# Splitting the first expert tile's head scoring between the mixer stage and the expert stage

## What was changed

The mixer scores only four of the first expert tile's eight heads (HEADS_AHEAD). The other four are scored in slots 2 to 45 of that tile in the expert stage, one query every four slots; the scoring of the next tile begins at slot 34 instead of 20 there, with a query every four slots instead of five. The softmax of the first tile is done in two halves. Mixer products go round over four PSUM banks (banks 0 to 3) instead of two, and wait for an older add.

```diff
+HEADS_AHEAD = 4
 class Scoring:
-    def exponentials(self, j):
+    def exponentials(self, heads):
-    def less_max(self):
+    def less_max(self, heads):
-    def softmax(self, j):
+    def softmax(self, j, heads):
 ...
 def mix_out(...):
-    BETWEEN = {2 * q - 4: q for q in range(FIRST, HALVES)}
+    UNITS = 2 * HEADS_AHEAD
+    BETWEEN = {2 * q - 4: q for q in range(FIRST, HALVES) if 2 * q - 4 <= UNITS}
+    bank_of = lambda q: q if q < 2 else (q - 2) % 4
+    gated_for = lambda q: 0 if q < 2 or q in (4, 5) else q - 1 if q < 4 else q - 3
 ...
                 def product(q):
-                    else:
-                        pe.wait_ge(gated, q - 1)
+                    elif gated_for(q):
+                        pe.wait_ge(gated, gated_for(q))
+                    if q >= 4:
+                        pe.wait_ge(copied, n_tiles)
                     for k in range(KD):
-                        last = nc.tensor.matmul(ps[:, q % 2, :], mixT[:, k, t * P:(t + 1) * P],
+                        last = nc.tensor.matmul(ps[:, bank_of(q), :], mixT[:, k, t * P:(t + 1) * P],
 ...
-                for m in range(HP + 1):          # tensor; scalar likewise
+                for m in range(UNITS + 1):
 ...
-                for h in range(PH):              # vector
+                for h in range(HEADS_AHEAD):
                     sc.pick(0, 2 * h)
                     sc.pick(0, 2 * h + 1)
                     sc.combine(h)
                     ...
                     if 2 + h < HALVES:
                         add(2 + h)
-                for q in range(2 + PH, HALVES):
+                sc.softmax(0, slice(0, HEADS_AHEAD))
+                for q in range(2 + HEADS_AHEAD, HALVES):
                     add(q)
-                sc.softmax(0)
 
 def peer(...):
-    Q_AT, Q_STEP = 20, 5
+    LATE = HP - 2 * HEADS_AHEAD
+    LATE_AT, LATE_STEP = 2, 4
+    q_step = lambda j: LATE_STEP if j == 1 else 5
+    q_at = lambda j: LATE_AT + LATE * LATE_STEP if j == 1 else 20
+    h_at = lambda j: q_at(j) - 9 if j == 1 else 8
+    late_pick = lambda n: LATE_AT + (n + 2) * LATE_STEP - 2
+    late_part = lambda h: late_pick(2 * (h - HEADS_AHEAD) + 1) + 3
 ...
+                    elif j == 0 and k >= HEADS_AHEAD * TOPK and k % (2 * TOPK) == 0:
+                        pool.wait_ge(sc.eid_ready, k // (2 * TOPK) - HEADS_AHEAD // 2 + 1)
 ...
+                def late_piece(k):               # vector
+                    n = unit_at(k, late_pick(0), LATE_STEP)
+                    if 0 <= n < LATE:
+                        sc.pick(0, 2 * HEADS_AHEAD + n)
+                    for h in range(HEADS_AHEAD, PH):
+                        at = k - late_part(h)
+                        if at == -1:
+                            sc.combine(h)
+                            ...
+                        elif h % 2 and 0 <= at < 6:
+                            step = (sc.place_of, sc.key_there, sc.key_number)[at % 3]
+                            step(h // 2, at // 3, 4)
+                            if at == 5:
+                                sc.expert_number(0, h // 2, 4)
+                    if k == late_part(PH - 1) + 6:
+                        sc.softmax(0, slice(HEADS_AHEAD, PH))
 ...
+                def late_piece(k):               # tensor; scalar has the copies
+                    n = unit_at(k, LATE_AT, LATE_STEP)
+                    if 0 <= n < LATE:
+                        sc.query(0, 2 * HEADS_AHEAD + n)
+                    if 1 <= n <= LATE:
+                        sc.scores(0, 2 * HEADS_AHEAD + n - 1)
```

More of the change, by code:

```diff
@@ L1932, in __init__ @@
         self.nc, self.kit, self.L, self.before = nc, kit, L, before
+        self.start = 2 * HEADS_AHEAD * before
+        self.tops = self.softs = self.numbers = 0
         (self.ss_ready, self.ms_ready, self.root_ready, self.h_ready, self.h_turned, self.hT_ready, self.q_ready,
@@ L1959, in query_copy @@
     def query_copy(self, j, q):
-        self.nc.scalar.wait_ge(self.q_ready, (j - self.before) * HP + q + 1)
+        self.nc.scalar.wait_ge(self.q_ready, j * HP + q - self.start + 1)
         self.nc.scalar.activation(self.q_sb[:, q % 2, :], self.kit.ps[:, 4 + q % 2, 0:P], ACT.Copy
@@ L1964, in scores_copy @@
     def scores_copy(self, j, q):
-        n = (j - self.before) * HP + q
+        n = j * HP + q - self.start
         self.nc.scalar.wait_ge(self.s_ready, n + 1)
@@ L1970, in scores_copy @@
                                   ).then_inc(self.s_copied, 1)
-    def exponentials(self, j):
-        self.nc.scalar.wait_ge(self.top_ready, j - self.before + 1)
-        self.nc.scalar.activation(self.gn, self.gn, ACT.Exp).then_inc(self.soft_ready, 1)
+    def exponentials(self, heads):
+        self.tops += 1
+        self.nc.scalar.wait_ge(self.top_ready, self.tops)
+        self.nc.scalar.activation(self.gn[:, heads, :], self.gn[:, heads, :], ACT.Exp).then_inc(self.soft_ready, 1)
     def turn_h(self, j):
@@ L2041, in combine @@
         self.link(self.top16(self.fv[:, h, :], self.fi[:, h, :], self.cand, self.rest))
-    def less_max(self):
-        self.nc.vector.tensor_tensor(self.gn, self.fv, self.fv[:, :, 0:1].to_broadcast([P, PH, TOPK]), ALU.subtract
+    def less_max(self, heads):
+        n = heads.stop - heads.start
+        self.nc.vector.tensor_tensor(self.gn[:, heads, :], self.fv[:, heads, :],
+                                     self.fv[:, heads, 0:1].to_broadcast([P, n, TOPK]), ALU.subtract
                                      ).then_inc(self.top_ready, 1)
-    def softmax(self, j):
[L2048 to L2053, removed]
+    def softmax(self, j, heads):
+        nc, link, n = self.nc, self.link, heads.stop - heads.start
+        self.softs += 1
+        nc.vector.wait_ge(self.soft_ready, self.softs)
+        link(nc.vector.tensor_reduce(self.gsum[:, 0, heads], self.gn[:, heads, :], AXX, ALU.add))
+        link(nc.vector.reciprocal(self.gsum[:, 1, heads], self.gsum[:, 0, heads]))
+        link(nc.vector.tensor_tensor(self.kit.gw[:, j % 2, :].rearrange("p (h k) -> p h k", k=TOPK)[:, heads, :],
+                                     self.gn[:, heads, :],
+                                     self.gsum[:, 1, heads][:, :, None].to_broadcast([P, n, TOPK]), ALU.mult))
     def matches(self, parts):
@@ L2084, in expert_number @@
         nc.vector.tensor_tensor(num[:, 0, n], num[:, 0, n], num[:, 1, n], ALU.add).then_inc(self.num_ready, 1)
-        nc.vector.wait_ge(self.num_ready, (j - self.before) * parts + part + 1)
+        self.numbers += 1
+        nc.vector.wait_ge(self.num_ready, self.numbers)
         nc.vector.tensor_copy(self.kit.eid[:, j % 2, n], num[:, 0, n]).then_inc(self.eid_ready, 1)
@@ L2115, in mix_out @@
         bufs = {**score_rows(qkvT),
-                "hT": sb("hT", [P, KD, P])[:], "q": sb("q", [P, 2, P])[:], "sv": sb("sv", [P, HP, TOPK])[:],
+                "hT": qkvT[:, :, :].rearrange("p c n -> p (c n)")[:, 8 * D:9 * D].rearrange("p (k n) -> p k n", k=KD),
+                "q": sb("q", [P, 2, P])[:], "sv": sb("sv", [P, HP, TOPK])[:],
                 "sif": sb("sif", [P, HP, TOPK])[:], "fv": sb("fv", [P, PH, TOPK])[:], "gn": sb("gn", [P, PH, TOPK])[:],
@@ L2175, in _ @@
                     sp.wait_ge(stored[b], 16 * ((n_tiles + 1 - b) // 2))
+                for part in range(4):
+                    sp.wait_ge(wq_in[part], 16)
             @block.tensor
@@ L2211, in _ @@
                 sc.turn_h(0)
-                for m in range(HP + 1):
-                    if m % 4 == 0 and m < HP:
+                for m in range(UNITS + 1):
+                    if m % 4 == 0 and m < UNITS:
                         pe.wait_ge(wq_in[m // 4], 16)
@@ L2217, in _ @@
                             turn(i)
-                    if m < HP:
+                    if m < UNITS:
                         sc.query(0, m)
@@ L2224, in _ @@
                 for q in range(FIRST, HALVES):
-                    if q not in (BETWEEN[m] for m in range(HP + 1) if m in BETWEEN):
+                    if q not in BETWEEN.values():
                         product(q)
@@ L2270, in _ @@
                         sc.scores_copy(0, m - 1)
-                sc.exponentials(0)
+                sc.exponentials(slice(0, HEADS_AHEAD))
             @block.vector
@@ L2302, in add @@
                         dve.wait_ge(sum_ready, q - 1)
-                    nc.vector.tensor_tensor(yb[:, half, :], ps[:, q % 2, :], gate_c[:, cols], ALU.mult
+                    nc.vector.tensor_tensor(yb[:, half, :], ps[:, bank_of(q), :], gate_c[:, cols], ALU.mult
                                             ).then_inc(gated, 1)
@@ L2327, in _ @@
                     sc.combine(h)
-                    if h == PH - 1:
-                        sc.less_max()
+                    if h == HEADS_AHEAD - 1:
+                        sc.less_max(slice(0, HEADS_AHEAD))
                     if h % 2:
@@ L2358, in peer @@
     A_AT, A_TURN = 30, 106
-    H_AT = 8
-    Q_AT, Q_STEP = 20, 5
[L2361 to L2364, removed]
+    LATE = HP - 2 * HEADS_AHEAD
```

(63 more changed lines are left out.)

## What the kernel has to compute

```python
def _peer(h, wq, keys, u_tab, v_tab):
    qr = (hf @ wq).reshape(T, PEER_HEADS, 2, PEER_DH)
    s = jnp.einsum("thpd,hpkd->thpk", qr, keys).astype(jnp.float32)
    sv, si = lax.top_k(s, PEER_TOPK)
    cand = (sv[:, :, 0, :, None] + sv[:, :, 1, None, :]).reshape(T, PEER_HEADS, -1)
    cid = (si[:, :, 0, :, None] * PEER_NKEYS + si[:, :, 1, None, :]).reshape(T, PEER_HEADS, -1)
    fv, fi = lax.top_k(cand, PEER_TOPK)
    eid = jnp.take_along_axis(cid, fi, axis=-1).reshape(T, -1)
    gw = jax.nn.softmax(fv, axis=-1).astype(h.dtype).reshape(T, -1)
    ...
        act = jax.nn.gelu(jnp.einsum("tkd,td->tk", u_tab[eb], hb))
        return jnp.einsum("tk,tkd->td", gb * act, v_tab[eb])

# in _layer:
    x = x + gt1 * mix(p, o, rows)          # mix ends with: concatenate([...]) @ w_out
    x = x + gt2 * peer(_rms(x, norm2) * (1 + sc2) + sh2)
```

## Baseline

| | us |
|---|---|
| median of 3 runs | 4658.55 (4650.15 to 4662.48) |
| profiled execution, its own time | 4647.37 |
| its span in the trace | 4645.6 |
| PE busy | 3804.8 (82%) |
| DVE busy | 2987.5 (64%) |
| ACT busy | 1666.5 (36%) |
| POOL busy | 1643.1 (35%) |
| expert rows moved by gathers | 1342.26 MB, 70.0% of 16 DMA engines' span |

### Its profile

One profiled execution on the slowest core, in us unless ns is written; L12 is line 12 of the kernel. 1 busy time (PEld: TensorE's weight loads), 2 busy tenths in 40 slices (PEclk: granted clock), 3 DMA queues, 4 the chain that ended last, 5 costly groups with the idle time before them and its releaser, 6 DMA issues. The chain is left out here.

```text
span 4645.6 us, 54461 instructions
## 1 busy us (share of the span) xinstructions
PE 3804.8 (82%) x18768; PEld 1967.2 (42%) x18768; DVE 2987.5 (64%) x6135; ACT 1666.5 (36%) x5125; POOL 1643.1 (35%) x1486
## 2 busy tenths in 40 slices
PE   5998888788887887887886777887788788788777
PEld 2566755343342442442442334685444244343222
DVE  2734457586676676685775896444867678577544
ACT  1112330333434434434442344333233434434333
POOL 0003430344444443444442332242244444344332
PEclk8998999999999999999998998898899999999999
DMA  6101182999999999999998997004499999999998
GB/s 249 50 30 76 40 316 77 406 421 421 421 411 422 420 409 405 422 418 421 418 412 336 407 390 285 24 3 154 173 421 421 421 421 413 421 413 421 420 421 340
DMA packets 274340, 1506.58 MB, mean 324 GB/s; under 512 B 25648, under 2 KB 75696, under 8 KB 103696
## 3 DMA queue, kind: packets, MB, share of 16 engines
q0 software_dynamic: 184320, 1342.26, 70.0%
q1 hardware_dynamic: 89744, 160.85, 9.7%
HBM read 1490.85 MB, written 12.16 MB: 324 GB/s over the span
## 5 line engine op out<-in xcount | busy, mean ns | idle before, releaser
L2678 PE MATMUL ps<-low,pediag 128*128 128x512 f32 x2304 | 1109.7, 612 | 238.0 <-ACT pediag L2602 235.7
L2485 DVE CUSTOM_DVE_ANT_0 low<-low,hc 128x1024 f32<-128x1024 f32 x576 | 706.2, 1226 | 432.4 <-DMA low<-in_experts_dram,eid 417.9
L2464 POOL DMA_INDIRECT low<-in_experts_dram,eid x570 | 607.8, 1066 | 869.2 <-PE ps L2678 806.2
L2678 PEld LDWEIGHTS ps<-low,pediag 128*128 128x128 f32 x2304 | 404.2, 190 | 876.9 <-ACT pediag L2602 560.5
L2678 PE MATMUL ps<-wide,pediag 128*128 128x512 f32 x1280 | 609.3, 611 | 161.9 <-ACT pediag L2602 155.7
L2594 ACT ACTIVATE low<-peact 128x1 f32<-128x1 f32 x1152 | 232.4, 202 | 1406.6 <-DVE peact L2485 1405.9
L2678 PE MATMUL ps<-wide_last,pediag 128*128 128x512 f32 x1024 | 496.3, 617 | 136.7 <-ACT pediag L2602 131.7
L2485 DVE CUSTOM_DVE_ANT_0 wide<-wide,hc 128x1024 f32<-128x1024 f32 x320 | 392.1, 1225 | 227.3 <-DMA wide<-in_experts_dram,eid 196.1
L2464 POOL DMA_INDIRECT wide<-in_experts_dram,eid x316 | 362.9, 1149 | 460.8 <-PE ps L2678 448.4
L2602 ACT ACTIVATE pediag<-cst,low 128x128 f32<-128x128 f32 x1152 | 462.4, 401 | 42.1 <-PE ps L2678 3.8
L2485 DVE CUSTOM_DVE_ANT_0 low<-wide_last,hc 128x1024 f32<-128x1024 f32 x256 | 313.7, 1225 | 211.2 <-DMA wide_last<-in_experts_dram,eid 205.2
(11 more groups left out here) (461 smaller groups left out, 4895.3 us busy)
## 6 DMA issues: line engine op xcount, KB each, us to landing
arena<-in_w_mod_dram SPq DMA_DIRECT2D x24, 1024.0 KB, 15.0
arena<-in_peer_wq_dram SPq DMA_DIRECT2D x8, 2048.0 KB, 21.0
scmw<-in_w_mod_dram SPq DMA_DIRECT2D x12, 1024.0 KB, 6.4
qkvT<-x_rows SPq DMA_DIRECT2D x21, 512.0 KB, 7.7
low<-in_experts_dram,eid POOLq DMA_INDIRECT x597
pjw<-in_w_in_dram SPq DMA_DIRECT2D x18, 512.0 KB, 3.8
plw<-in_w_in_dram SPq DMA_DIRECT2D x18, 512.0 KB, 17.3
wide<-in_experts_dram,eid POOLq DMA_INDIRECT x405, 9.0
```

The lines of the kernel that those rows point to most:

```text
L2464: nc.gpsimd.indirect_dma_start(rows[g % RING], None, table, bass.IndirectOffsetOnAxis(eid[:, j % 2, k:k + 1], 0)).then_inc(e_in[g % RING], 16)
L2485: nc.vector.tensor_tensor_reduce(out=dot_out if final else rows[g % RING][:, 0:D], in0=rows[g % RING][:, 0:D], in1=hc[:, j % 2, :], scale= ...
L2678: last = nc.tensor.matmul(ps[:, half, :], diag[:, g % DIAGS, :], rows[g % RING][:, D + half * 512:D + (half + 1) * 512], start=k == 0, sto ...
```

## Timing with the edit

Run time went down by 1.2%.

| | before, us | after, us |
|---|---|---|
| median | 4654.35 (4648.75 to 4662.48, 4 runs) | 4599.72 (4598.27 to 4603.66, 4 runs) |
| profiled execution, its own time | 4647.37 | 4599.22 |
| its span in the trace | 4645.6 | 4597.4 |

The ratio is 0.9883, 95% interval 0.9864 to 0.9901: faster by 54.6 us. The forecast was 4625, range 4603 to 4648, a gain of 33 us against the 4658.55 known then.

A forecast was written before the change was run, and what follows sets the result against it. The prediction took the gathers (DMA) to bound the expert stage, so an earlier start is won: 27 us in layer 1 plus 22 in layer 0, 49 - 16 charged = 33 us, so 4625 us, range 4603 to 4648.

The forecast's parts named there:

- the gathers bound the expert stage: Expert stage: DMA at its full 421 GB/s, about 2.5 us per 1 MB slot; every microsecond of earlier start is won if it stays full.
- 22 us won in layer 0: Layer 0's mixer: eight queries with scores and a wait for an add leave TensorE's chain, winning about 22 us.
- eight queries with scores (19 us): Layer 0's mixer: eight queries with their scores leave TensorE's chain, 19 us.
- one wait of 6.7 us for an add: Layer 0's mixer: TensorE's wait of 6.7 us for an add leaves its chain.
- 27 us won in layer 1: End of layer 1's mixer: dots begin near 3313 instead of 3340.01, 27 us won.
- The first gather was to come 12 us sooner: Layer 1's mixer: last product ends at 3289 instead of 3301, with three queries fewer ahead and older adds to wait for.
- VectorE would be through early: Layer 1's mixer: with four heads moved, VectorE is through near 3299, and the products and stores set the end.
- the phase lasts 23 to 24 us past the last product: End of both mixers: 23 us in layer 0, 24 in layer 1, since the last store queues behind seven gathers.
- A charge of 8 us per layer for an overfull VectorE: First expert tile: about 42 us of VectorE work per 16 slots of 40 us of DMA, charged 8 us per layer.
- the forecast's slower case: First 115 slots: overfull VectorE runs the gather ring dry; 40 us per layer return against 49 won, near 4690; slower 0.07.
- its 40 us: First expert tile: its slots take the 40 us of VectorE work put on the four heads that move.

## Review

### Why the change won more than forecast

The main cause: half of the first tile's scoring left a stretch in which VectorE and TensorE set the end while DMA was busy for less than half of the time (0.36 and 0.48 of it in the two layers), for one where DMA sets the pace and VectorE had idle time. With this alone the kernel took 4619.9 us against 4655.2, 35 us less; with the four banks alone 4645.5, 10 us less; with both 4599.7, 55 us less. In layer 0 the two parts add up: the first dot product, counted from the mixer's first product, comes 19.7 us sooner with the split alone, 11.3 with the banks alone, 29.5 with both. In layer 1 they need each other: 13.9 and 2.5 us alone, 23.0 together. There VectorE sets the start as long as it scores all eight heads, so that a faster TensorE wins little; and once four heads have left, two banks make TensorE wait 7.7 us for VectorE to take a product out of its bank. Of the 10 us by which 55 exceeds the sum of 35 and 10, the starts of both layers together give 5; where the rest comes from was not shown.

The forecast gain was 33 us, and the traces show 48: 11 of the 15 more because the moved scoring cost far less in the first tiles than the 8 us charged for each, 8 because layer 0's mixer won 29.5 us and not 22, less 4 because layer 1's won 23 and not 27.

The Trainium skill's page "Perfetto Trace Analysis" (Optimization Strategy) says that a kernel whose most-contended engine changes over time may gain by interleaving its regimes. The trace agrees: the expert stages start 29.5 and 23.0 us sooner, counted from each mixer's first product. The same section says that a gap that recurs on the busy engine can mean too few buffers. The trace agrees here too: the four waits of TensorE for VectorE, 10.1 us together in layer 0's mixer before, are gone with four banks.

Point by point:

- That the gathers bound the expert stage, so that every microsecond of an earlier start is won: right. Starts were 52.6 us earlier in the traces, and 48.2 us of that reached the end of the span.
- 22 us won in layer 0: 29.5 measured. That TensorE's chain sets the end there was right; its terms were mis-sized. Forecast were eight queries with scores (19 us) and one wait of 6.7 us for an add; the forecast added these up to 26 and credited 22 without a reason. In the trace before, a query with its scores follows another every 2.0 us (TensorE starts them at 754.81, 756.82 and 758.83 us), so the eight are worth about 16. The waits for VectorE were 10.1 us in four pieces, not 6.7. And the product behind the longest wait took 9.68 us where the others take 7.03, a term that the forecast did not have: the granted clock had fallen to its lower level of 1.2 GHz during the wait. 16 + 10.1 + 2.7 is 29, of 29.7 us by which TensorE's chain from first to last product got shorter. The windows of the kernel before, first the product ahead of the wait, then the wait's end and 4.7 us of the product behind it (window, us, busy and count of TensorE, its weight loads, VectorE, ScalarE, GpSimd; granted clock, DMA share, GB/s):

```profile
780.50:787.50 7.00, 7.00 (x18) 2.95 (x17) 6.41 (x27) 1.56 (x2) 0.00 (x0) 1.00 0.15 59
793.00:799.00 6.00, 4.68 (x6) 2.13 (x7) 3.09 (x7) 0.00 (x0) 0.00 (x0) 0.50 0.21 87
```

- 27 us won in layer 1: 23.0 measured. The first gather was to come 12 us sooner; counted from the first product it came after 79.0 us instead of 87.7, 8.8 sooner: three queries fewer at 2.0 us, and two waits for VectorE that are gone, 2.6 us together. That VectorE would be through early was right: its last add ends at 3269, 21 us ahead of the dots.
- That the phase lasts 23 to 24 us past the last product, since the last store queues behind seven gathers: the length was right (23.0 and 24.6 us from first gather to first dot), the reason wrong. SyncE waited 2.2 us for that store in layer 0 and 8.0 in layer 1, and then 19.0 and 11.5 for the other engines. With five gathers ahead instead of seven, in otherwise the same mixer, the dots began 5.3 and 5.2 us sooner behind the same 2.2 and 8.0 us. So the end moves with the gathers themselves, 2.6 us for each, about what one takes to be moved. The first dot came 1.1 and 1.2 us after the last of the seven had landed, and 1.1 and 1.0 us after the last of the five.
- A charge of 8 us per layer for an overfull VectorE: this is the step that failed most, 16 us charged where the first tiles took 1.1 and 1.9 us more. Over the whole expert stages (in layer 0 up to the last dot but four) it was 1.1 and 1.8 us more, about as much as with the four banks alone, where no scoring moved (1.0 and 1.9). VectorE does fall behind. After, the dot of slot 8 starts at 814.24 and that of slot 32 at 881.27: 67.0 us for 24 slots, where the kernel before took 60.6 us at the gathers' pace (the rows after come first):

```profile
814.24 1.23 DVE L2510 CUSTOM_DVE_ANT_0 wide<-wide,hc 128x1024 f32<-128x1024 f32 x1
...
881.27 1.23 DVE L2510 CUSTOM_DVE_ANT_0 wide<-wide,hc 128x1024 f32<-128x1024 f32 x1
```

```profile
843.38 1.23 DVE L2485 CUSTOM_DVE_ANT_0 wide<-wide,hc 128x1024 f32<-128x1024 f32 x1
...
903.95 1.22 DVE L2485 CUSTOM_DVE_ANT_0 wide<-wide,hc 128x1024 f32<-128x1024 f32 x1 [1.25 <-DMA wide<-in_experts_dram,eid]
```

But the stretch is short, not the first 115 slots of the forecast's slower case: counted from slot 8, VectorE is 0.4 us behind the kernel before at slot 24, 6.5 at slot 32 and 0.7 again at slot 96 (1.5, 7.5 and 1.6 in layer 1), and in layer 0 the dot of slot 128 comes 303.3 us after that of slot 8, against 302.7 before. The row buffers already filled or in flight keep DMA busy meanwhile. With six buffers instead of eight the same work costs 8.5 and 9.9 us per layer: the charge would have been about right for that ring. What was left out is that a lag costs nothing as long as gathers are queued to cover it. An estimate of how long that is: the first gather of a stage, with none ahead of it, lands 7.0 us after its start. With eight buffers and the lag made up, a gather landed after 15.1 us (median, 1040 to 1117 us after), so some 8 us of other gathers stood ahead of it, more than the lags of 6.5 and 7.5. With six it landed after 9.6 us in the kernel before, with under 3 us ahead of it.

How the idle time was used up is read from VectorE's waits in the first tile of layer 0, over the same 96 slots or one more. Before, over 240 us (engine, line, what it waited for: us in total, times, longest):

```profile
DVE low L2485 <- DMA low<-in_experts_dram,eid: 28.8, 27, 2.1
DVE wide L2485 <- DMA wide<-in_experts_dram,eid: 28.1, 27, 1.5
DVE pess L2004 <- ACT hc L1946: 2.1, 1, 2.1
```

After, over 245 us:

```profile
DVE pesv L2027 <- ACT qkvT L1972: 10.0, 8, 2.4
DVE low L2510 <- DMA low<-in_experts_dram,eid: 2.2, 4, 0.9
DVE pess L2008 <- ACT hc L1949: 1.6, 1, 1.6
```

Before, VectorE stood 56.9 us waiting for rows, more than the work that moved there: from slot 8 to the end of the tile its busy time rose from 218.5 to 253.5 us, by 35. After, it waits for rows 2.2 us. The room is used up, by that work and by 10.0 us in which VectorE waits for ScalarE to copy scores (L1972), a wait that the forecast did not have; and the kernel pays next to nothing for it. Had the forecast set its 40 us against these 57 us, and a lag against the queue of gathers, the charge would have been near nothing.

Where the lag builds up is seen in VectorE's timeline after, around slots 27 to 29, where the late heads' numbers (L2080, L2084) meet the next tile's normalisation (L2020, L2022). In slots 24 to 32 VectorE is busy 23.1 of 25.9 us, where the kernel before took 19.9 us at the gathers' pace. In slots 8 to 24 VectorE kept that pace, and TensorE too, which the profile shows busy 40.4 of 41.1 us:

```profile
865.28 1.23 DVE L2510 CUSTOM_DVE_ANT_0 wide<-wide,hc 128x1024 f32<-128x1024 f32 x1
866.44 0.08 DVE L2510 DVE_READ_ACCUMULATOR2_ANT peact<- 128x1 f32 x1
866.44 0.69 DVE L2080 TENSOR_TENSOR qkvT<-qkvT,pesif 128x512 f32<-128x512 f32 x1
867.16 0.16 DVE L2014 RECIPROCAL pess<-pess 128x1 f32<-128x1 f32 x1
867.36 1.28 DVE L2020 SCALAR_TENSOR_TENSOR hc<-qkvT,pess 128x1024 f32<-128x1024 f32 x1
868.67 1.23 DVE L2022 TENSOR_TENSOR hc<-hc,qkvT 128x1024 f32<-128x1024 f32 x1
869.93 1.23 DVE L2510 CUSTOM_DVE_ANT_0 low<-low,hc 128x1024 f32<-128x1024 f32 x1
...
873.13 0.69 DVE L2084 TENSOR_REDUCE penum<-qkvT 128x32 f32<-128x512 f32 x1
...
874.41 1.23 DVE L2510 CUSTOM_DVE_ANT_0 low<-low,hc 128x1024 f32<-128x1024 f32 x1
```

Three dots start at 865.28, 869.93 and 874.41, 4.6 and 4.5 us apart, where the gathers deliver one every 2.5.

So the forecast sum of 22 + 27 won and 16 charged, 33 us, became 52.6 won and 4.6 given back, with 0.2 us from ahead of the first mixer: 48.2 in the traces. The median difference of 54.6 holds some 6 us more because the kernel before was profiled in one of its faster runs (4647.4 against a median of 4654.4). What makes its runs differ was not tried; the stretch from the last dot but four of layer 0's expert stage to layer 1's first product took 757 to 767 us in the four traces with eight row buffers, all with the same code there.

### What to carry to other kernels

Work that sets the end of one stage is cheap in a stage bound by DMA, as long as two things are read from that stage: the time that the engine spends waiting for DMA (57 us here, for 35 of moved work), and how much transfer is queued to cover the time that it falls behind. A stretch in which an engine is overfull is priced by what its lag exceeds that queue by, not by the overfull sum itself. And a wait of one engine for another to free a bank is worth something only where that engine sets the end: the four banks won 11.3 us alone in layer 0 and 2.5 in layer 1, but 9.1 in layer 1 once half of the scoring had left.

### What the runs showed of the hardware

The end of a phase moved with the gathers that GpSimd had started ahead, though nothing in the program's own waits asks for them there: with the last product and the store at the same times, five gathers instead of seven brought the next phase's first dot 5.3 us forward in layer 0, and the time from first gather to first dot fell from 24.6 to 19.4 us in layer 1. Issuing two gathers takes only 2.5 us of GpSimd (one every 1.24). In all eight phase ends of the kept traces that have the landing and where VectorE was not the last, the first dot came 1.0 to 1.2 us after the last gather had landed. In those traces GpSimd's semaphore instruction of the block's end comes 0.3 to 0.4 us after that landing and those of the other engines behind it (797.30 and 797.42 us in layer 0 after), so that GpSimd is the one that holds the others.

TensorE's granted clock fell to 1.2 GHz while it waited 6.7 us for a bank, and the next product took 9.68 us instead of 7.03; behind waits of 1.1 us, with the clock at 2.4 GHz, a product took 7.11. So the wait of 6.7 us cost about 9.4.
